# Expert weights laid out by pairs in 16 KB runs, and the last w_down by column parts with its last quarter alone

### Which function is being tuned?

```python
def _hier_moe(h, ..., w_gate, w_up, w_down):      # 16 experts, D_MODEL 2048, EXPERT_FF 512
    ...                                           # top expert group, top 2 experts in it -> combine
    a = jnp.einsum('nd,edf->nef', hf, w_gate)     # w_gate, w_up: 16 x 2048 x 512
    v = jnp.einsum('nd,edf->nef', hf, w_up)
    act = jax.nn.silu(a) * v * combine[:, :, None]
    out = jnp.einsum('nef,efd->nd', act, w_down)  # w_down: 16 x 512 x 2048
    return out.reshape(b, s, d)

h2 = _rmsnorm(x, g_ffn)
x = x + _hier_moe(h2, ...)
return _rmsnorm(x, g_final)
```

### Which lines change?

The host stores w_gate, w_up and w_down by pairs, so that one row group of both experts lies in one 2 MB block, 16 KB for each partition. All weights from pair 1 on are loaded as such 2 MB items, and so is the second part of pair 0; the order of the gate and up groups is plain. The w_down of the last pair has an array of its own: two items with the first 1024 columns, one with the third quarter, and two single slabs with the last quarter. The order of products, sums and final norm at the end follows those parts.

```diff
-          consts, dft_tokens, dft_channels, pool_windows, x_cols, out):
+          consts, dft_tokens, dft_channels, pool_windows, x_cols, down_last, out):
     f32, f32r, i32 = mybir.dt.float32, mybir.dt.float32r, mybir.dt.int32
...
-        up_v = w_up.rearrange("(q e) (g p h k) n -> q g h e p (k n)", e=2, p=P, h=2, k=KPB)
-        gate_wide_v = w_gate.rearrange("(q e) (g p k) n -> q g e p (k n)", e=2, p=P, k=2 * KPB)
-        up_wide_v = w_up.rearrange("(q e) (g p k) n -> q g e p (k n)", e=2, p=P, k=2 * KPB)
-        down_rows_v = w_down.rearrange("(q e) (c p r) m -> q c r e p m", e=2, p=P, r=2)
-        down_wide_v = w_down.rearrange("(q e) (c p r) m -> q c e p (r m)", e=2, p=P, r=2)
-        down_v = w_down.rearrange("(q e) (c p r) (n m) -> q n c r p e m", e=2, p=P, r=2, n=2)
-
         HALVES = 2 * NB * NB
 
         U_MEAN, U_AB = (0, 1, 4, 5), (2, 3, 6, 7)
...
+                uses += acts(pair)
+                for n in range(NB):
+                    uses += late_sums(pair, n)
         order = {name: i for i, name in enumerate(uses)}
 
...
-        def wide_items(pair):
-
-            gate_up = [((pair, 8 * g + 2 * which + e), (pair, 8 * g + 4 + 2 * which + e))
-                       for g in range(2) for which in range(2) for e in range(2)]
-            down = [((pair, DOWN + 4 * c + e), (pair, DOWN + 4 * c + 2 + e)) for c in range(2) for e in range(2)]
-            return gate_up, down
-
         def single(pair, ks):
 
             return [((pair, k),) for k in ks]
 
-        stream = single(0, range(DOWN)) + single(1, (0, 1)) + single(0, range(DOWN, PAIR_SLABS)) + single(1, range(2, PAIR_SLABS))
+        def both(pair, ks):
+
+            return [((pair, k), (pair, k + 1)) for k in ks]
+
+        ONCE = {(0, DOWN - 4): SLOTS - 2, (0, DOWN - 3): SLOTS - 1}
+        stream = single(0, range(DOWN)) + both(1, (0,)) + both(0, range(DOWN, PAIR_SLABS, 2))
+        stream += both(1, range(2, PAIR_SLABS, 2))
         for pair in range(2, PAIRS):
-            gate_up_items, down_items = wide_items(pair)
             if pair < LAST:
-                stream += gate_up_items + down_items
+                stream += both(pair, range(0, PAIR_SLABS, 2))
             else:
-                stream += gate_up_items[:4] + single(pair, (8, 9, 12, 13, 10, 11, 14, 15)) + single(pair, range(DOWN, PAIR_SLABS))
-        ONCE = {(0, DOWN - 3): SLOTS - 1, (0, PAIR_SLABS - 2): SLOTS - 2}
+                stream += both(pair, range(0, PAIR_SLABS - 2, 2)) + single(pair, (PAIR_SLABS - 2, PAIR_SLABS - 1))
         home, turn_of, needed, signalled = {}, {}, {}, [0] * SLOTS
         ring, at = [], 0
         for item in stream:
...
+        loads = ring[:len(RING)] + single(0, (DOWN - 4, DOWN - 3)) + ring[len(RING):]
         spent = [list(home.values()).count(s) for s in range(SLOTS)]
         assert len(home) == SLABS and at == SLABS - ONCE_SLOTS
...
-            def slab_source(pair, k, halves=False):
-
-                if k < DOWN:
-                    return (gate_v, up_v)[k % 4 // 2][bass.ds(pair, 1), k // 8, k // 4 % 2, k % 2].rearrange("q p m -> p (q m)")
-                if halves:
-                    half, c = divmod(k - DOWN, FC)
-                    return down_v[bass.ds(pair, 1), half, c // 2, c % 2].rearrange("q p e m -> p (q e) m")
-                c, e = divmod(k - DOWN, 2)
-                return down_rows_v[bass.ds(pair, 1), c // 2, c % 2, e].rearrange("q p m -> p (q m)")
-
-            def wide_source(pair, k):
-
-                if k < DOWN:
-                    return (gate_wide_v, up_wide_v)[k % 4 // 2][bass.ds(pair, 1), k // 8, k % 2].rearrange("q p m -> p (q m)")
-                return down_wide_v[bass.ds(pair, 1), (k - DOWN) // 4, k % 2].rearrange("q p m -> p (q m)")
-
-            def slab_place(s, halved):
-
-                return slot[s][:].rearrange("p (e m) -> p e m", e=2) if halved else slot[s][:]
+            def array_at(k):
+
+                return ((w_gate, w_up)[k % 4 // 2], k // 4) if k < DOWN else (w_down, (k - DOWN) // 2)
+
+            def slab_source(pair, k):
+
+                w, g = array_at(k)
+                return w[bass.ds(pair, 1), g, :, k % 2].rearrange("q p m -> p (q m)")
+
+            def both_source(pair, k):
+
+                w, g = array_at(k)
+                return w[pair, g].rearrange("p e m -> p (e m)")
 
             for item in loads:
...
-                if len(item) == 2:
-                    sp.dma_start(twin[s // 2][:], wide_source(pair, k)).then_inc(slot_full[s], 16)
+                if pair == LAST and k >= DOWN:
+                    j, odd = divmod(k - DOWN, 2)
+                    if len(item) == 2:
+                        sp.dma_start(twin[s // 2][:], down_last[j]).then_inc(slot_full[s], 16)
+                    else:
+                        sp.dma_start(slot[s][:], down_last[j, :, odd * SLOT:(odd + 1) * SLOT]).then_inc(slot_full[s], 16)
+                elif len(item) == 2:
+                    sp.dma_start(twin[s // 2][:], both_source(pair, k)).then_inc(slot_full[s], 16)
                 else:
-                    sp.dma_start(slab_place(s, pair == LAST and k >= DOWN),
-                                 slab_source(pair, k, pair == LAST)).then_inc(slot_full[s], 16)
+                    sp.dma_start(slot[s][:], slab_source(pair, k)).then_inc(slot_full[s], 16)
             sp.wait_ge(rounds_ready, 1)
             more = sp.value_load(rounds[0:1, 0:1], min_val=1, max_val=MAX_ROUNDS)
...
-            def down_half(half, chunks):
-
-                for c in chunks:
-                    s = slab_in(LAST, DOWN + half * FC + c)
-                    for n in range(2):
-                        for e in range(2):
-                            at = (e * 2 + n) * BLK
-                            last = nc.tensor.matmul(bank[2 + 2 * half + n][e * CAP:(e + 1) * CAP, :],
-                                                    act_cols[:, c, e * CAP:(e + 1) * CAP],
-                                                    slot[s][:, at:at + BLK], start=c == 0, stop=c == FC - 1)
-                    last.then_inc(slot_free[s], 1)
+            def first_columns(c):
+
+                s = slab_in(LAST, DOWN + c)
+                for n in range(2):
+                    for e in range(2):
+                        at = (e * 2 + n) * BLK
+                        last = nc.tensor.matmul(bank[2 + n][e * CAP:(e + 1) * CAP, :],
+                                                act_cols[:, c, e * CAP:(e + 1) * CAP],
+                                                slot[s][:, at:at + BLK], start=c == 0, stop=c == FC - 1)
+                last.then_inc(slot_free[s], 1)
+
+            def late_columns(n, j):
+
+                s = slab_in(LAST, DOWN + FC + 2 * (n - 2) + j)
+                for i in range(2):
+                    c = 2 * j + i
+                    for e in range(2):
+                        at = (i * 2 + e) * BLK
+                        last = nc.tensor.matmul(bank[2 + n][e * CAP:(e + 1) * CAP, :],
+                                                act_cols[:, c, e * CAP:(e + 1) * CAP],
+                                                slot[s][:, at:at + BLK], start=c == 0, stop=c == FC - 1)
+                last.then_inc(slot_free[s], 1)
 
...
                 sums(pair - 1, 0)
-                gate_up(pair, *((0, 1) if pair == 1 else (1, 0)))
+                gate_up(pair, 0, 1)
                 sums(pair - 1, 1)
                 if not odd_pair:
                     gather_part(turn, 4)
                     gather_part(turn, 5)
-                gate_up(pair, *((1, 0) if pair == 1 else (0, 1)))
+                gate_up(pair, 1, 0)
...
-                for g, which in ((2, 0), (2, 1), (3, 0), (3, 1)) if pair == 1 else ((2, 0), (3, 0), (2, 1), (3, 1)):
+                for g, which in ((2, 0), (2, 1), (3, 0), (3, 1)):
...
                     read_out(("act", pair, half))
-                    down_half(0, (2 * half, 2 * half + 1))
-                down_half(1, (0,))
+                    first_columns(2 * half)
+                    first_columns(2 * half + 1)
                 sums(pair, 0)
-                down_half(1, (1,))
                 sums(pair, 1)
-                down_half(1, (2, 3))
-                for t in range(TC):
-                    for n in (2, 3):
-                        if t == 0:
-                            pe.wait_ge(down_lo, pair * NB + n + 1)
-                            scatter(pair % 2, n, t, take_bank(("sum", pair, n, t))).then_inc(swap_full, 1)
-                        else:
-                            scatter(pair % 2, n, t, bank[n - 2]).then_inc(last_full, 1)
+                late_columns(2, 0)
+                late_columns(2, 1)
+                late_columns(3, 0)
+                sums(pair, 2)
+                late_columns(3, 1)
+                sums(pair, 3)
 
...
             def last_square(i, in_round_one=True):
 
-                t, n = divmod(i, 2)
-                if in_round_one and t == 0:
+                n, t = divmod(i, TC)
```

(107 more changed lines are left out.)

### What did one profiled run look like?

The page is one execution under the profiler, slowest core; times in us unless marked ns, Lnnn a source line. Parts: engine busy times, 40 slices in busy tenths (PEclk is TensorE's granted clock), DMA queues, the critical chain, the costliest instruction groups (busy, mean ns, idle before and its releaser), DMA issues.

```text
span 691.3 us, 7345 instructions
## 1 busy us (share of the span) xinstructions
PE 646.7 (94%) x3070; PEld 356.0 (51%) x3070; DVE 222.5 (32%) x378; ACT 147.7 (21%) x228; POOL 14.3 (2%) x12
## 2 busy tenths in 40 slices
PE   8999999999999999999999989999888889979992
PEld 7787889887778543334443334444333344323331
DVE  4545537454554521211331221141121124102124
ACT  5565335344445000100100100000010000000034
POOL 0000000002200000000000000000000000000002
PEclk9999999999999999999999999999999999999997
DMA  9989951155956899999999999999999999999993
GB/s 325 386 266 376 382 197 62 62 183 191 413 185 230 317 408 425 420 421 430 428 427 430 427 428 427 430 428 428 423 428 430 427 427 427 428 429 419 413 363 129
DMA packets 45316, 246.73 MB, mean 357 GB/s; under 512 B 6112, under 2 KB 8544, under 8 KB 29792
## 3 DMA queue, kind: packets, MB, share of 16 engines
q1 hardware_dynamic: 44992, 245.63, 88.0%
q10 hardware_dynamic: 288, 0.60, 0.2%
HBM read 244.11 MB, written 2.10 MB: 356 GB/s over the span
## 4 chain that ended last, share of the span: by engine, by line
PE 76%; DMA 16%; DVE 3%; issue 1%; ACT 1%; SPq 1%; DVEq 0%; ACTq 0%
PE bank L761 27%; DMA twin<-in_w_down 12%; PE bank L791 10%; PE bank L532 8%; PE bank L534 8%; PE bank L533 8%; DMA twin<-in_w_up 3%; PE bank L819 2%; PE bank L724 2%; PE bank L726 2%; PE bank L820 2%; DMA twin<-in_w_in 1%; PE bank L811 1%; PE bank L614 1%; PE bank L623 1%
## 5 line engine op out<-in xcount | busy, mean ns | idle before, releaser
L761 PE MATMUL bank<-twin,picked 128*64 128x512 f32 x1016 | 232.5, 603 | 12.4 <-issue 7.5
L761 PEld LDWEIGHTS bank<-twin,picked 128*64 128x64 f32 x1016 | 73.0, 138 | 148.7 <-issue 147.5
L1276 DVE TENSOR_TENSOR w_lo<-twin,w_hi 128x1024 fp32r<-128x1024 f32 x63 | 77.1, 1225 | 87.0 <-ACT w_hi L992 87.0
L791 PE MATMUL bank<-twin,act_cols 128*64 128x512 f32 x440 | 98.6, 594 | 6.1 <-DMA twin<-in_w_down 5.8
L532 PE MATMUL bank<-w_hi,tr_hi 128*128 128x512 f32 x252 | 100.2, 397 | 3.2 <-DVE tr_lo L1269 2.7
L534 PE MATMUL bank<-w_hi,tr_lo 128*128 128x512 f32 x252 | 98.5, 391 | 0.0
L533 PE MATMUL bank<-w_lo,tr_hi 128*128 128x512 f32 x252 | 98.5, 391 | 0.0
L992 ACT CAST w_hi<-twin 128x1024 fp32r<-128x1024 f32 x63 | 65.9, 1048 | 93.8 <-PE bank L534 90.0
L1499 DVE TENSOR_TENSOR xs<-bank,xs 128x512 f32<-128x512 f32 x64 | 41.2, 686 | 92.0 <-PE bank L820 92.0
L791 PEld LDWEIGHTS bank<-twin,act_cols 128*64 128x64 f32 x440 | 32.9, 137 | 64.2 <-issue 63.0
L532 PEld LDWEIGHTS bank<-w_hi,tr_hi 128*128 128x128 f32 x252 | 47.3, 188 | 19.4 <-DVE tr_lo L1269 4.0
(11 more groups left out here) (153 smaller groups left out, 381.5 us busy)
## 6 DMA issues: line engine op xcount, KB each, us to landing
twin<-in_w_gate SPq DMA_DIRECT2D x22, 2048.0 KB, 21.1
twin<-in_w_up SPq DMA_DIRECT2D x22, 2048.0 KB, 20.9
twin<-in_w_down SPq DMA_DIRECT2D x20, 2048.0 KB, 20.9
twin<-in_w_down SPq DMA_DIRECT2D x23, 1024.0 KB, 12.0
twin<-in_w_up SPq DMA_DIRECT2D x20, 1024.0 KB, 10.4
twin<-in_w_gate SPq DMA_DIRECT2D x19, 1024.0 KB, 9.1
twin<-in_w_out SPq DMA_DIRECT2D x16, 1024.0 KB, 5.1
twin<-in_w_in SPq DMA_DIRECT2D x15, 1024.0 KB, 14.0
```

What stands on the lines that cost most here:

```text
L761: last = nc.tensor.matmul(bank[which][e * CAP:(e + 1) * CAP, :], picked[:, kk, at:at + CAP], slot[slabs[e]][:, k * BLK:(k + 1) * BLK], sta ...
L791: last = nc.tensor.matmul(bank[2 + n][e * CAP:(e + 1) * CAP, :], act_cols[:, c, e * CAP:(e + 1) * CAP], slot[slabs[e]][:, n * BLK:(n + 1) ...
L1276: nc.vector.tensor_tensor(w_lo[:, h], slot[j % MIX_SLOTS][:, h * HALF:(h + 1) * HALF], w_hi[:, h].bitcast(f32), ALU.subtract).then_inc(lo_ ...
```

### How fast was the old version?

| | |
|---|---|
| time before, median of 3 runs | 691.39 us (691.29 to 692.41) |
| the profiled execution, its own time | 693.15 us |
| its span in the trace | 691.3 us |
| TensorE (PE) busy | 646.7 us, 94% |
| VectorE (DVE) busy | 222.5 us, 32% |
| ScalarE (ACT) busy | 147.7 us, 21% |
| main DMA queue | 44992 packets, 245.63 MB, 88.0% of 16 engines |
| mean rate over the span | 357 GB/s |

### Did it help?

Change in run time: +0.40%.

| | before | changed |
|---|---|---|
| time, median of 9 runs each | 691.73 us (690.93 to 692.92) | 694.56 us (693.60 to 696.83) |
| ratio | | 1.0040, 95% interval 1.0029 to 1.0050 |
| the profiled execution, its own time | 693.15 us | 694.49 us |
| its span in the trace | 691.3 us | 692.6 us |
| last product with w_down ends | 676.1 us | 678.8 us |

The change made the kernel slower by 0.4%, 2.8 us. The spans in the two traces differ by 1.3 us only: the profiled execution of before (693.15 us) was slower than all nine timed ones, that of the changed kernel close to its median. So the traces are read for where time goes, and the timed medians for how much.

What follows compares the result with a forecast made beforehand. From about 242 us to the end of the weights, transfers were taken to bound the kernel. An earlier last product (0.5) and a shorter tail (1.7) summed to 2.2 us, giving 689.1 us, range 686.9 to 690.9.

Steps and rivals of the forecast that it cites:

- two terms, 0.5 and 1.7: At the end: last column product 0.5 us earlier, near 675.6 not 676.1; work behind it 1.7 us shorter.
- The new layout changes nothing in the bulk: Middle of the kernel: items already come in 16 KB runs at about 428 GB/s, so no gain there.
- 16 KB runs gain about 1.2 us on pairs 0 and 1: Loads of pairs 0 and 1: about 32 MB at 428 instead of 420 to 425 GB/s save about 1.2 us.
- The last w_down and the runs ahead of it gain about 3 us: Last w_down (4 KB runs, 408 falling to 354 GB/s) and the 8 KB runs ahead of it: about 3 us saved.
- The second 2 MB item lands at 660, and from there TensorE needs 15.7 us: Last pair: columns 2 and 3 of the first half land about 660; TensorE's chain then ends near 675.6.
- seven terms: TensorE's chain behind that landing: columns 3.6 us, casts 1.4, four sums 2.4, then 3.6, 1.8, 1 and 1.8.
- One block less behind the last product gives 1.7 us: Ahead of the last scaling: one low part (0.70) and one addition (0.70) fewer, and their shadows, about 1.7 us.
- The way to the other side: Last pair: early sums ahead of late columns hold TensorE, swap bank waits add 2 us, 692.5 us; slower had 0.07.

### Why was the prediction wrong?

Forecast was 689.1 us, a gain of 2.3 on 691.39, the median known then (its two terms, 0.5 and 1.7, add up to 2.2); measured was 694.56, a loss of 2.8 against 691.73 for the kernel before. Main cause: TensorE's work in the last pair, not the transfers, carries the time to the end, and the change made that work wait. It loads the first 1024 columns of the last w_down as two 2 MB items and does all four early sums, those of these columns, ahead of the late columns. In its trace TensorE waits 2.6 us behind 658 us (0.76 for data, 1.40 for casts, 0.41 for a swap bank) up to the last product, where before it waited 1.5, and 1.1 us of sums more stand ahead of that product. With the last w_down loaded in single slabs again and the third quarter's products put back between the early sums the kernel took 692.71 us, 1.9 us less. The rest goes with the supply of the first pairs: with pairs 0 and 1 loaded in single slabs again, in the old order, it took 693.42, 1.1 us less. With all of it put back, and the 16 KB layout of the other pairs and the new final norm kept, it took 691.63, the time of the kernel before. The 1.9 us stand clear of the noise; each step of 1.1 us alone does not, though it came out twice (694.56 to 693.42, and 692.71 to 691.63).

**"The new layout changes nothing in the bulk."** Right: 427 to 428 GB/s between 320 and 600 us in both traces. The Trainium skill, DMA: Bandwidth & Descriptors, section Bandwidth, puts the ceiling of the fabric at 435 GB/s, so by that page little is left to gain there; by the same section a 16 MB transfer reached 425. The trace agrees, with 428.

**"16 KB runs gain about 1.2 us on pairs 0 and 1."** Wrong in sign, and this is the first step that failed. The rate did rise, from about 421 to about 430 GB/s, but the prediction counted the length of the runs and not that a 2 MB item needs two slots free. One of these items left at 264.3 us, where a single slab had gone out at 260.4, and the rate fell to 238 to 352 GB/s in four windows of 2 us, 2.1 us of data. Between 240 and 320 us the changed kernel moved 0.42 MB less than before, 1.0 us lost instead of 1.2 gained. With the single slabs and their old order and slots the dip was gone, and 1.1 us with it. Which of these three did it was not tested apart; the times of the issues speak for the size.

**"The last w_down and the runs ahead of it gain about 3 us."** The rate came as forecast, 424 and 423 GB/s where before had 408 and 354, but its worth was read too high. From 600 to 666 us the changed kernel moved 0.83 MB more, 1.9 us. Less the 1.0 us lost in pairs 0 and 1 that leaves a lead of about 0.9 us at 666, where the prediction had 4.3 for the last slab. What was still to come behind 666 us gives the same: 2.92 MB before and 2.58 MB with the change, 0.8 us. From 666 to 674 us the transfers fade out in both kernels, with a DMA share of 0.85 and 0.77.

**"The second 2 MB item lands at 660, and from there TensorE needs 15.7 us."** This is the step that decided the forecast. The chain was found rightly, and its length nearly: its seven terms add up to 15.6, and it took 16.2. Its start was wrong, for two reasons. The item landed at 662.4 and not at 660, as the landing was worked out from the too early end above. And a landing at 660 could not have started these products: TensorE was at those of the first item until 661.8, as their inputs are ready only at 658.1 and they take 3.65 us. So of the 3.2 us between the forecast end of the last product, 675.6, and the measured 678.8, about 1.8 are TensorE's own earlier work, 0.8 the wait for the landing, and 0.5 the longer chain. Even with the item there at 660, the last product would have ended near 678.0, an estimate from these figures, and not 0.5 us ahead of the 676.1 of before.

Between the two traces the last product's end moves from 676.1 to 678.8. That loss has four parts: the columns start 0.3 us later; TensorE waits 0.8 us for the landing and not 1.5; the early sums take 4.2 us and not 2.2, as they stand bare behind two casts and an addition instead of between products that are ready; and the third quarter's sums, 1.1 us, now stand ahead of the last product. 0.3 - 0.7 + 2.0 + 1.1 = 2.7. How little faster data can do here, the kernel before shows when its last w_down comes in 8 KB runs: its one wait of 1.5 us went from the trace, and the time was 691.07 against 691.71, a ratio with 1 inside its interval.

**"One block less behind the last product gives 1.7 us."** Right, to the tenth: from the last product to the end of the last scaling 8.9 us before, 7.2 us after. (The 8.3 us that the prediction read ends with the last row of the chain of waits; one more scaling follows it.) But 1.1 us of it is only moved ahead of that product, and with everything else put back the third quarter's cast came 1.24 us late as well, so that the new order at the end brought no net gain (691.63 us).

**The way to the other side** was named: early sums ahead of all late columns, and waits on the swap banks, 692.5 us with 7% for slower. Its place was the right one, and the early sums did take 2.0 us more. But the wait on a swap bank was 0.41 us; 1.40 were the wait for the two casts, which the prediction had in its own sum. So the agreement of the 2 us is partly luck, and the measured time lies another 2 us above that price. Moving the sums back alone did not help (694.91 us): the 2 MB item then was not there yet, 1.15 us, and the third quarter's cast came late, 1.24 us. The single slabs alone gave 1.3 us (693.25), both together 1.9.

What stays open: the traces account for 1.3 us of difference and the medians for 2.8. The trace of before is of an execution 1.4 us above the median. It shows stretches with a low granted clock, 0.66 from 415 to 420 us and 0.69 from 505 to 510, and that of the changed kernel shows none there; whether they are the 1.4 us was not tested. The delayed cast was read from traces; no run took it away.

### What carries over to other kernels?

A larger DMA item costs twice beyond its rate: it leaves only when all its slots are free, and it can be used only when all of it has landed. Where there is slack at both ends, that need not show; at the first refill of a ring and behind the last loads, count it in time before counting the rate. And before faster transfers are priced at the end of a kernel, add up the work of the engine that uses them from the last point where it truly waited: only the waits behind that point can be gained. Moving a block of work from behind the last product to ahead of it gains only where that engine would have waited.

### What did the runs show of the hardware?

At about the same DMA share (1.00 to 1.03 of the engines' time) the rate from HBM to the 128 partitions, single core, was 428 GB/s in 2 MB items with runs of 16 KB, 420 to 425 in single slabs with runs of 8 KB, and 408 and 354 in the two windows from 650 to 666 us with 4 KB runs from two experts' weights. The busy share does not show the difference. With the 4 KB runs alone replaced in the kernel before, by 8 KB runs out of one block of 1 MB for each slab, the rate from 660 to 666 us rose from 354 to 429 GB/s at a share of 1.02 and 1.03. Length and place of the runs changed together there, so which of the two did it is not shown.

TensorE's granted clock fell to 0.50, the lower of its two levels (1.2 GHz), from 668 to 670 us in the trace of the changed kernel with the last w_down in single slabs. TensorE had waited 1.41 us, done four products and waited 0.42 us. The next sums took 0.63 to 0.75 us for each product, where the same products took 0.39 to 0.47 us in the changed kernel. There TensorE made nearly the same waits, 1.40 and 0.41 us, and the clock stayed at 1.00.
